# Hybrid decoder layer on eight cores: half-size first units, query units over two passes, own norm from the residual rows, stores on two queues

## The chip, the cores and the metric

The kernel runs on the 8 cores of one Trainium2 chip. Each core computes 64 of the 512 tokens of the output and repeats what all of them need. The metric is the device time in microseconds of the slowest core. TensorE (PE) multiplies, VectorE (DVE), ScalarE (ACT) and GpSimd (POOL) work elementwise, SyncE (SP) and ScalarE issue the DMAs.

## The reference

```python
h = rmsnorm(x, norm_g)                      # x: 512 x 2048, float32
proj = h @ w_in                             # 2048 x 6152
q, k, v, f_logit, z_attn, x_lru, z_lru = split(proj)
log_f = log_sigmoid(f_logit + b_f)
attn = forgetting_attention(q, k, v, log_f)  # 8 heads of 128, causal, + cumulative log_f
attn = rmsnorm(attn, attn_norm_g) * silu(z_attn)
u = causal_depthwise_conv(x_lru, conv_w, conv_b)          # width 4
lru = rg_lru(u, w_rg, b_rg, w_ig, b_ig, lru_lambda)       # h_t = a_t h_(t-1) + sqrt(1-a_t^2) i_t u_t
lru = rmsnorm(lru, lru_norm_g) * silu(z_lru)
x = x + concat(attn, lru) @ w_out
return rmsnorm(x, final_norm_g)
```

## The kernel before

All weights and x come through a ring of buffers in "units" of 128 x 1024 float32 (512 KB). The function `stream()` writes out the order of all 155 units by hand, and every engine walks this one list; SP issues the DMA of a unit when the unit that held the same buffer before has been used (`SLOT`, `BEFORE`). The first ring has 8 buffers.

- **First pass, 8 steps.** Step s has `x` unit s (two slices of 128 features by 512 tokens), `XA` unit s (recurrent input weights, first half) and two query units `Q`. ScalarE makes the high part of x (scaled by the norm's gain) and of the weight unit (L661), VectorE the low part, which is the unit less its high part (L1023 for x, L1031 for weights). TensorE then multiplies 24 times, high by high, high by low and low by high (L385 to L387), in `x_step`. The query units need no parts: `own_step` (L414) multiplies them in full float32 with `own_g`, the core's own 64 tokens of x times the gain, made by VectorE from the unit `own`. GpSimd squares every slice of x and adds the squares up for the norm (L933, L935).
- Then the forget gate's matmuls, from x kept in SBUF.
- **Second pass, 8 steps.** `XB` (second half of the recurrent weights), and the `ZL` units (gate of the recurrent group) by `own_step`. In it the convolution and the recurrence gates of the first four channel groups: `gate` on TensorE, sigmoid on ScalarE (tiles r_gate, i_gate), then `decays` and `mult_sqrt` on ScalarE, `mult_square`, `recur` and the scan `neg_c` on VectorE. TensorE needs `neg_c` at the matmul with head_of_row (L495).
- Keys and scores (`KT`, `ZA`), softmax, values (`V`, `xn`), and the output projection (`OL`, `OA`; L618), whose last units arrive at the very end.
- **Closing steps.** y gets the attention part added (L1173), is squared for the final norm, the two halves of the partition range are summed by a small matmul (L655), and both halves of y are scaled and stored by SP with four DMAs (L378).

Work that belongs between two units is hung on a unit: `after(kind, i)` of an engine runs when that engine has got four units (`AHEAD`) past unit (kind, i), `early(n)` when it comes to unit number n. Each engine is in order, so a wait in such a piece holds all that follows on that engine.

The mean square of the own tokens (`rstd_own`) comes from a tile `x_own` of 1 MB, which ScalarE loads and squares over 2048 columns. The residual rows `x_res` (512 KB) are loaded late, in the output projection. The masks own_key, cap and own_mask are VectorE's first work, behind the DMA of `param`.

## Time and profile before

| what | value |
|---|---|
| timed runs | 350.84, 330.60, 350.90 us; median 350.84 |
| the profiled execution | 332.6 us; span of its slowest core 330.9 us |
| spans of the cores | 327.1 to 330.9 us, granted clock 0.991 to 0.994 |
| TensorE busy | 306.2 us (93%) |
| weight loads busy | 211.3 us (64%) |
| VectorE, ScalarE, GpSimd busy | 161.4, 123.7, 113.7 us |
| DMA | 80.10 MB, 242 GB/s over the span |
| the chain that ended last | TensorE 80%, DMA 10%, VectorE 6% |

The span runs from the first to the last instruction of a core; the time of the execution has a little more around it. "Idle before" in a row is the time its engine stood still just ahead of the instruction, with what ended that. A DMA's "us to landing" counts from its issue.

### The profile page before, as it was taken

What the parts mean: (1) busy time and instruction counts of PE and PEld (TensorE: products, weight loads), DVE (VectorE), ACT (ScalarE), POOL (GpSimd) and SP (SyncE); (2) the same over time, 40 slices, a digit from 0 to 9 for tenths busy, and PEclk for the clock granted to TensorE, in tenths of its full rate; (3) what the DMA queues carried; (4) which work ended last, traced back from release to release, by engine and by line L of the source; (5) the groups of instructions that cost most, each with busy time, mean ns of one, the idle gap of its engine ahead of it and who ended that gap; (6) DMA issues with size and microseconds to landing.
All of it is one profiled execution on the core that took longest, in us unless ns stands there. A gap on an engine that the chain in (4) does not pass through costs nothing.

```text
span 330.9 us, 4419 instructions; the slowest of 8 cores (327.1 to 330.9 us)
## 1 busy us (share of the span) xinstructions
PE 306.2 (93%) x1758; PEld 211.3 (64%) x1758; DVE 161.4 (49%) x198; ACT 123.7 (37%) x189; POOL 113.7 (34%) x93
## 2 busy tenths in 40 slices
PE   0399989999999999999999999999999999999990
PEld 0266656664666656657768777877744888888320
DVE  0865685676946511793495213339676332210202
ACT  2242452220607339602453335351137643432001
POOL 6375597630051537892024412359100000000010
PEclk9999999999999999999999999999999999999997
DMA  5999898898646455776999657767699999999952
GB/s 157 308 338 295 265 324 205 265 299 235 182 109 192 147 169 148 198 209 200 272 301 353 241 146 212 215 208 225 175 263 304 318 323 334 316 337 317 326 188 63
DMA packets 23396, 80.10 MB, mean 242 GB/s; under 512 B 2768, under 2 KB 2896, under 8 KB 23248
## 3 DMA queue, kind: packets, MB, share of 16 engines
q1 hardware_dynamic: 22640, 77.60, 77.6%
q10 hardware_dynamic: 736, 2.22, 2.2%
q8 instruction: 14, 0.23, 0.3%
q14 instruction: 6, 0.05, 0.1%
HBM read 79.29 MB, written 0.52 MB: 241 GB/s over the span
## 4 chain that ended last, share of the span: by engine, by line
PE 80%; DMA 10%; DVE 6%; SPq 1%; ACT 1%; issue 1%; ACTq 0%
PE bank L385 14%; PE bank L414 12%; PE bank L386 12%; PE bank L387 12%; PE bank L512 8%; DMA raw_late<-in_OA 5%; PE bank L607 4%; PE bank L618 4%; PE bank L530 3%; PE bank L533 3%; PE bank L532 3%; DMA raw_ring<-in_x 3%; DMA param<-in_param 2%; DVE xT_lo L1023 1%; PE bank L452 1%; DVE u L1090 1%
## 5 line engine op out<-in xcount | busy, mean ns | idle before, releaser
L385 PE MATMUL bank<-xT_hi,w_hl_ring 128*128 128x512 f32 x128 | 52.6, 411 | 15.3 <-DVE w_hl_ring L1031 15.2
L386 PE MATMUL bank<-xT_lo,w_hl_ring 128*128 128x512 f32 x128 | 51.1, 399 | 0.0
L387 PE MATMUL bank<-xT_hi,w_hl_ring 128*128 128x512 f32 x128 | 50.9, 398 | 0.0
L385 PEld LDWEIGHTS bank<-xT_hi,w_hl_ring 128*128 128x128 f32 x128 | 24.7, 193 | 29.3 <-DVE w_hl_ring L1031 18.6
L414 PE MATMUL bank<-raw_ring,own_g 128*64 128x512 f32 x168 | 42.0, 608 | 0.0
L939 POOL TENSOR_TENSOR u_hl<-u,u_hl 128x512 fp32r<-128x512 f32 x8 | 14.3, 1787 | 70.4 <-ACT u_hl L661 70.4
L1031 DVE TENSOR_TENSOR w_hl_ring<-raw_ring,w_hl_ring 128x1024 fp32r<-128x1024 f32 x16 | 27.2, 1701 | 17.8 <-ACT w_hl_ring L661 17.7
L1023 DVE SCALAR_TENSOR_TENSOR xT_lo<-raw_ring,param,xT_hi 128x512 fp32r<-128x512 f32 x16 | 22.9, 1468 | 18.6 <-ACT xT_hi L661 18.6
L1166 DVE TENSOR_TENSOR qk_lo<-bank,qk_hi 128x512 fp32r<-128x512 f32 x16 | 11.0, 688 | 39.2 <-ACT qk_hi L661 39.2
L1001 POOL TENSOR_TENSOR y<-y,gain_out 128x512 f32<-128x512 f32 x1 | 1.3, 1275 | 83.8 <-ACT junk L661 83.8
L387 PEld LDWEIGHTS bank<-xT_hi,w_hl_ring 128*128 128x128 f32 x128 | 24.6, 192 | 5.6
L386 PEld LDWEIGHTS bank<-xT_lo,w_hl_ring 128*128 128x128 f32 x128 | 24.8, 194 | 4.9
L661 ACT ACTIVATE xT_hi<-raw_ring,param 128x512 fp32r<-128x512 f32 x16 | 10.7, 715 | 38.4 <-DMA raw_ring<-in_x 34.1
L661 ACT ACTIVATE qk_hi<-bank 128x512 fp32r<-128x512 f32 x16 | 9.6, 597 | 41.0 <-PE bank L533 37.1
L933 POOL TENSOR_TENSOR sq<-raw_ring 128x512 f32<-128x512 f32 x15 | 18.3, 1217 | 19.1 <-DMA raw_ring<-in_x 17.8
L512 PEld LDWEIGHTS bank<-q_all,raw_ring 128*128 128x128 f32 x176 | 20.7, 192 | 5.9 <-issue 5.7
L935 POOL TENSOR_TENSOR sq_sum<-sq_sum,sq 128x512 f32<-128x512 f32 x15 | 22.5, 1501 | 1.2
L512 PE MATMUL bank<-q_all,raw_ring 128*128 128x64 f32 x176 | 21.6, 276 | 0.0
L385 PE MATMUL bank<-pT_hi,xn_hl_ring 128*128 128x512 f32 (+1 forms) x64 | 21.4, 334 | 0.0
L530 PE MATMUL bank<-xT_hi,qk_hi 128*128 128x512 f32 (+1 forms) x64 | 21.1, 329 | 0.0
L387 PE MATMUL bank<-pT_hi,xn_hl_ring 128*128 128x512 f32 (+1 forms) x64 | 20.7, 323 | 0.0
L386 PE MATMUL bank<-pT_lo,xn_hl_ring 128*128 128x512 f32 (+1 forms) x64 | 20.6, 321 | 0.0
(193 smaller groups left out, 552.1 us busy)
## 6 DMA issues: line engine op xcount, KB each, us to landing
raw_ring<-in_Q SPq DMA_DIRECT2D x16, 512.0 KB, 6.8
raw_ring<-in_ZL SPq DMA_DIRECT2D x16, 512.0 KB, 6.5
raw_ring<-in_KT SPq DMA_DIRECT2D x11, 512.0 KB, 6.1
raw_ring<-in_ZA SPq DMA_DIRECT2D x10, 512.0 KB, 5.6
raw_ring<-in_x SPq DMA_DIRECT2D x8, 512.0 KB, 8.2
raw_ring<-in_XA SPq DMA_DIRECT2D x8, 512.0 KB, 8.8
raw_ring<-in_XB SPq DMA_DIRECT2D x8, 512.0 KB, 4.3
raw_ring<-in_OL SPq DMA_DIRECT2D x8, 512.0 KB, 5.0
```

Source lines behind the costliest of these rows:

```text
L385: nc.tensor.matmul(dst, a_hi, b_hi, start=start, stop=False)
L386: nc.tensor.matmul(dst, a_hi, b_lo, start=False, stop=False)
L387: return nc.tensor.matmul(dst, a_lo, b_hi, start=False, stop=stop)
L414: mm = nc.tensor.matmul(bank[rows, b, :], own_g[:, k, :], raw(n)[:, g * S:(g + 1) * S], start=k == 0, stop=k == KC - 1)
L512: mm = nc.tensor.matmul(dst[:, :, h, :], w[:, h * P:(h + 1) * P], q, start=True, stop=True)
L530: nc.tensor.matmul(dst, q1, xT_hi[:, k, 0:n], start=k == 0 and j > 0, stop=False, skip_group_check=True)
L661: return nc.scalar.activation(dst, src, f, **kw)
L933: nc.gpsimd.tensor_tensor(sq[:], src, src, ALU.mult).then_inc(sq_made, 1)
L935: nc.gpsimd.tensor_tensor(sq_sum[:], sq_sum[:], sq[:], ALU.add).then_inc(sq_added, 1)
L939: nc.gpsimd.tensor_tensor(u_hl[:, 1, :], u[:, t % GROUP, :], u_hl[:, 0, :].bitcast(F32), ALU.subtract).then_inc(u_split, 1)
L1023: ins = nc.vector.scalar_tensor_tensor(out=xT_lo[:, k, :], in0=src[:, kk * S:(kk + 1) * S], scalar=col(V_G, k), in1=xT_hi[:, k, :].bitcast ...
L1031: ins = nc.vector.tensor_tensor(lo[:, 0:cols], src[:, 0:cols], hi[:, 0:cols].bitcast(F32), ALU.subtract)
```

## The change

1. **Half-size first units.** x0 and XA0 come as two halves each, first halves first; a half is split and multiplied when it is there. VectorE's masks move behind the third step, the load of the forget-gate weights `wf` behind the head. `own` comes in the second step and TensorE meets it there.
2. **Query units over two passes.** 0, 1, 1, 1, 2, 2, 2, 3 of them in the steps of the first pass; the last four in the second pass, ahead of the `ZL` units. The turn of q (four transposes) moves from the second step of the second pass to the fifth, its copy on ScalarE behind the second decay.
3. **Own norm from the residual rows.** `x_res` is loaded in the first pass, squared over 1024 columns, and a small matmul with `pair` sums the two partition halves. `x_own` is gone, and so is the late load.
4. **Closing steps.** The second half of y is added and squared in two pieces; their sums meet in the small matmul instead of a VectorE reduction. ScalarE stores the first half of y, SP the second.

```diff
+PIECES = ((0, slice(0, S)), (1, slice(0, S // 2)), (1, slice(S // 2, S)))
+OWN_A = shares([("Q", i) for i in range(12)], (0, 1, 1, 1, 2, 2, 2, 3))
+OWN_B = shares([("Q", i) for i in range(12, 16)] + [("ZL", i) for i in range(15)], (3, 3, 3, 2, 2, 2, 2, 2))
...
     for s in range(8):
-        units += [("x", s), ("XA", s)] + [("own", 0)] * (s == 0) + [("Q", 2 * s), ("Q", 2 * s + 1)]
+        units += [("x", s), ("XA", s)] + [("own", 0)] * (s == 1) + OWN_A[s]
     for s in range(8):
-        units += [("XB", s)] + [("gA", 0)] * (s == 0) + [("ZL", 2 * s)] + [("ZL", 2 * s + 1)] * (s < 7)
+        units += [("XB", s)] + [("gA", 0)] * (s == 0) + OWN_B[s]
...
+                if n in HEAD:
+                    sp.dma_start(raw(n)[:, 0:S], args[kind][i][:, 0:S]).then_inc(head_loaded[HEAD.index(n)], 16)
+                    if n == HEAD[1]:
+                        for m in HEAD:
+                            sp.dma_start(raw(m)[:, S:UNIT], args[UNITS[m][0]][0][:, S:UNIT]
+                                         ).then_inc(raw_loaded[SLOT[m]], 16)
+                    continue
...
-            for half, ready in ((0, y_ready_act), (1, y_ready_dve)):
-                sp.wait_ge(ready, 1)
-                for g, rows in enumerate(ROWS):
-                    at = (2 * half + g) * S
-                    sp.dma_start(args["out"][:, at:at + S], y[rows, half, :]).then_inc(stored, 16)
+            sp.wait_ge(y_ready_dve, 1)
+            store(sp, 1)
...
+                    if n in HEAD:
+                        pe.wait_ge(head_lo, 2 * kk + 2)
...
+                if s == 5:
+
+                    pe.wait_ge(consts_made, 1)
+                    pe.wait_ge(own_squared, 1)
+                    nc.tensor.matmul(bank[:, 7, 0:2], pair[:], rstd_own[:].broadcast_to([P, 2]), start=True, stop=True
+                                     ).then_inc(own_summed, 1)
...
                     pe.wait_ge(f_copied, 1)
-                    pe.wait_ge(q_copied, 1)
-                    turn(zq, 7, q_turned)
...
+                if s == 4:
+
+                    pe.wait_ge(q_copied, 1)
+                    pe.wait_ge(gate_read, 2 * GROUP)
+                    turn(zq, 7, q_turned)
...
-            pe.wait_ge(y_squared, 2)
-            nc.tensor.matmul(bank[:, 6, 0:2], pair[:], ms_y[:], start=True, stop=True).then_inc(y_paired, 1)
+            for piece in range(3):
+                pe.wait_ge(y_squared, piece + 1)
+                mm = nc.tensor.matmul(bank[:, 6, 0:2], pair[:], ms_y[:, piece:piece + 1].broadcast_to([P, 2]),
+                                      start=piece == 0, stop=piece == 2)
+            mm.then_inc(y_paired, 1)
...
+            for kk in range(2):
+                half = slice(kk * S, (kk + 1) * S)
+                act.wait_ge(*((head_loaded[0], 16) if kk == 0 else (raw_loaded[SLOT[HEAD[0]]], 16)))
+                activate(xT_hi[:, kk, :], raw(HEAD[0])[:, half], ACT.Copy, scale=col(V_G, kk)).then_inc(head_hi, 1)
+                act.wait_ge(*((head_loaded[1], 16) if kk == 0 else (raw_loaded[SLOT[HEAD[1]]], 16)))
+                activate(unit_hi_lo(HEAD[1])[0][:, half], raw(HEAD[1])[:, half], ACT.Copy).then_inc(head_hi, 1)
+            act.dma_start(wf_raw[:], args["wf"]).then_inc(wf_loaded, 16)
...
-                if n == 8:
-                    act.dma_start(x_own[:], args["x_own"]).then_inc(x_own_loaded, 16)
-                if n == 16:
+                if n == 9:
+                    act.dma_start(x_res[:].rearrange("p a c -> p (a c)"), args["x_res"]).then_inc(x_own_loaded, 16)
+                if n == 15:
                     act.wait_ge(x_own_loaded, 16)
-                    activate(x_own_sq[:], x_own[:], ACT.Square, accum_out=rstd_own[:]).then_inc(own_squared, 1)
+                    activate(x_own_sq[:], x_res[:], ACT.Square, accum_out=rstd_own[:]).then_inc(own_squared, 1)
...
-                if (kind, i) == ("ZL", 1):
+                if (kind, i) == ("ZL", 7):
                     act.wait_ge(q_turned, 1)
                     activate(by_rows(q_all[:]), turned(7), ACT.Copy).then_inc(q_ready, 1)
...
+                if n == 11:
+                    nc.vector.tensor_scalar(own_key[:], key_no[:], param[:, V_POS:V_POS + 1], None, ALU.is_equal)
+                    step(nc.vector.tensor_scalar(cap[:], key_no[:], param[:, V_POS:V_POS + 1], None, ALU.is_le))
+                    nc.vector.tensor_scalar(cap[:], cap[:], -0.5, HUGE, ALU.add, ALU.mult)
...
-            step(nc.vector.reduce_sum(rstd_y[:], bank[:, 6, 0:2], AX_X))
-            nc.vector.tensor_scalar(rstd_y[:], rstd_y[:], 1.0 / D, EPS, ALU.mult, ALU.add).then_inc(y_var, 1)
+            nc.vector.tensor_scalar(rstd_y[:], bank[:, 6, 0:1], 1.0 / D, EPS, ALU.mult, ALU.add).then_inc(y_var, 1)
```

How the engines' order moves is shown at three places. VectorE at its first instructions, before (xT_lo is the low part of x, w_hl_ring that of a weight unit):

```order
L1041 TENSOR_SCALAR own_key<-key_no,param 128x128 [waits zeroed,params_loaded]
L1042 TENSOR_SCALAR cap<-key_no,param 128x128
L1043 TENSOR_SCALAR own_mask<-token_group,param 128x512 [waits dve_step]
L1045 TENSOR_SCALAR cap<-cap 128x128
L1023 SCALAR_TENSOR_TENSOR xT_lo<-raw_ring,param,xT_hi 128x512 [waits hi_ready]
L1023 SCALAR_TENSOR_TENSOR xT_lo<-raw_ring,param,xT_hi 128x512
L1031 TENSOR_TENSOR w_hl_ring<-raw_ring,w_hl_ring 128x1024 [waits hi_ready]
L1051 TENSOR_TENSOR own_g<-raw_ring,param 128x1024 [waits raw_loaded2]
```

Its first instructions now:

```order
L1095 SCALAR_TENSOR_TENSOR xT_lo<-raw_ring,param,xT_hi 128x512 [waits head_hi,zeroed,params_loaded]
L1100 TENSOR_TENSOR w_hl_ring<-raw_ring,w_hl_ring 128x512 [waits head_hi]
L1095 SCALAR_TENSOR_TENSOR xT_lo<-raw_ring,param,xT_hi 128x512 [waits head_hi]
L1100 TENSOR_TENSOR w_hl_ring<-raw_ring,w_hl_ring 128x512 [waits head_hi]
L1074 SCALAR_TENSOR_TENSOR xT_lo<-raw_ring,param,xT_hi 128x512 [waits hi_ready]
L1074 SCALAR_TENSOR_TENSOR xT_lo<-raw_ring,param,xT_hi 128x512
L1082 TENSOR_TENSOR w_hl_ring<-raw_ring,w_hl_ring 128x1024 [waits hi_ready]
L1114 TENSOR_TENSOR own_g<-raw_ring,param 128x1024 [waits raw_loaded4]
```

The masks own_key, cap and own_mask have left the place ahead of the first low parts, these come in halves of 512 columns, and own_g follows the second step's parts where it followed the first's.

SP's queue at the start, before and now (in_XA are the weights of the recurrent input, in_own the core's own tokens):

```order
L372 DMA raw_ring<-in_x 128x1024
L372 DMA raw_ring<-in_XA 128x1024
L372 DMA raw_ring<-in_own 128x1024
L372 DMA raw_ring<-in_Q 128x1024 x2
L372 DMA raw_ring<-in_x 128x1024
L372 DMA raw_ring<-in_XA 128x1024
L372 DMA raw_ring<-in_Q 128x1024
L372 DMA raw_ring<-in_Q 128x1024 [waits sq_made,lo_ready_dve]
L372 DMA raw_ring<-in_x 128x1024 [waits lo_ready_dve]
```

```order
L395 DMA raw_ring<-in_x 128x512
L395 DMA raw_ring<-in_XA 128x512
L398 DMA raw_ring<-in_x 128x512
L398 DMA raw_ring<-in_XA 128x512
L401 DMA raw_ring<-in_x 128x1024
L401 DMA raw_ring<-in_XA 128x1024
L401 DMA raw_ring<-in_own 128x1024
L401 DMA raw_ring<-in_Q 128x1024
L401 DMA raw_ring<-in_x 128x1024
L401 DMA raw_ring<-in_XA 128x1024
```

x1 and XA1 stand ahead of own and the first query unit, and one query unit, not four, stands among the first eight units.

ScalarE in the second pass, around the fourth gate and the decays of channel groups 0 to 3, before and now:

```order
L661 ACTIVATE r_gate<-bank,param 128x512 [waits gates_done]
L661 ACTIVATE i_gate<-bank,param 128x512 [waits gates_done]
L661 ACT_TABLE_LOAD [waits gate_read]
L661 ACTIVATE decay<-r_gate,neg_s_111 128x512 [waits sp_ready]
L661 ACTIVATE r_gate<-r_gate,s_110 128x512
L661 ACTIVATE decay<-r_gate,neg_s_111 128x512 [waits gate_read]
L661 ACTIVATE r_gate<-r_gate,s_110 128x512
L661 ACTIVATE decay<-r_gate,neg_s_111 128x512 [waits gate_read]
L661 ACTIVATE r_gate<-r_gate,s_110 128x512
L661 ACTIVATE w_hl_ring<-raw_ring 128x1024 [waits unit_used,raw_loaded4]
```

```order
L700 ACTIVATE r_gate<-bank,param 128x512 [waits gates_done]
L700 ACTIVATE i_gate<-bank,param 128x512 [waits gates_done]
L700 ACT_TABLE_LOAD [waits gate_read]
L700 ACTIVATE decay<-r_gate,neg_s_110 128x512 [waits sp_ready]
L700 ACTIVATE r_gate<-r_gate,s_109 128x512
L700 ACTIVATE decay<-r_gate,neg_s_110 128x512 [waits gate_read]
L700 ACTIVATE r_gate<-r_gate,s_109 128x512
L700 ACTIVATE q_all<-bank 128x4x2x64 [waits q_turned]
L700 ACTIVATE decay<-r_gate,neg_s_110 128x512 [waits gate_read]
L700 ACTIVATE r_gate<-r_gate,s_109 128x512
```

The copy into q_all, which waits for the turn of q on TensorE, now stands between the second decay and the third; before, it stood ahead of the first gate's sigmoids.

## Rows read from the trace of the kernel before

**Rows 1.** The cores: span and mean granted TensorE clock of two of the eight.
```profile
core 2: 330.9 us, clock 0.994
...
core 4: 329.4 us, clock 0.991
```

**Rows 2.** Waits of TensorE on cores 2, 3, 4: total us, times, longest.
```profile
PE bank L385 <- DVE w_hl_ring L1031: 15.2, 2, 13.8
...
PE bank L385 <- DVE w_hl_ring L1031: 15.9, 4, 11.2
...
PE bank L385 <- DVE w_hl_ring L1031: 14.9, 3, 14.3
```

**Rows 3.** The chain that ended last, core 2, opening: start us, us, what.
```profile
0.82 6.73 DMA param<-in_param
...
11.20 1.32 DVE xT_lo L1023 x2
12.53 1.15 DVE w_hl_ring L1031
13.81 0.77 PE bank L385
```

**Rows 4.** Stretches, core 2: engines busy (x instructions), PEclk, DMA share, GB/s.
```profile
2.00:5.40 3.40, 0.00 (x0) 0.00 (x0) 0.00 (x0) 1.22 (x2) 2.79 (x10) 1.00 0.71 174
16.00:32.00 16.00, 16.00 (x62) 10.35 (x61) 10.12 (x6) 4.69 (x6) 10.50 (x8) 1.00 0.99 328
300.00:318.00 18.00, 18.00 (x124) 8.81 (x124) 2.52 (x5) 3.39 (x8) 1.27 (x1) 1.00 0.99 325
```

**Rows 5.** The same chain, core 2, from the first query units on.
```profile
22.20 1.87 PE bank L414 x8
...
53.99 1.87 PE bank L414 x8
...
61.56 1.87 PE bank L414 x8
...
130.43 1.87 PE bank L414 x8
...
147.74 1.05 PE bank L495 x2
```

**Rows 6.** Timeline, core 2, second step: start us, us, engine, line, out<-in, idle before.
```profile
16.83 1.33 ACT L661 ACTIVATE xT_hi<-raw_ring,param 128x512 fp32r<-128x512 f32 x2 [5.42 <-DMA raw_ring<-in_x]
...
18.19 3.08 DVE L1023 SCALAR_TENSOR_TENSOR xT_lo<-raw_ring,param,xT_hi 128x512 fp32r<-128x512 f32 x2 [3.19 <-ACT xT_hi L661]
...
21.19 2.31 DVE L1031 TENSOR_TENSOR w_hl_ring<-raw_ring,w_hl_ring 128x1024 fp32r<-128x1024 f32 x1
```

**Rows 7.** Timeline, core 2, gates and decays in the second pass.
```profile
124.97 0.69 ACT L661 ACTIVATE i_gate<-bank,param 128x512 f32<-128x512 f32 x1
...
131.62 0.71 ACT L661 ACTIVATE decay<-r_gate,neg_s 128x512 f32<-128x512 f32 x1
...
143.41 1.18 DVE L1223 TENSOR_TENSOR_SCAN neg_c<-ones_row,bank 8x512 f32<-8x512 f32 x1
```

**Rows 8.** DMA issues: tile, queue, count, KB each, us to landing.
```profile
x_own<-in_x_own ACTq DMA_DIRECT2D x1, 1024.0 KB, 9.4
```

**Rows 9.** Timeline, core 2, the last output units and the closing steps.
```profile
311.97 7.04 PE L618 MATMUL bank<-raw_ring,mixA 128*64 128x512 f32 x32
...
319.09 1.08 PE L618 MATMUL bank<-raw_late,mixA 128*64 128x512 f32 x4
...
321.57 1.08 PE L618 MATMUL bank<-raw_late,mixA 128*64 128x512 f32 x4 [0.17 <-DMA raw_late<-in_OA]
322.70 0.75 DVE L1173 SCALAR_TENSOR_TENSOR y<-bank,rstd_A,y 128x512 f32<-128x512 f32 x1 [7.13 <-PE bank L618]
...
324.68 0.16 DVE L1338 TENSOR_REDUCE rstd_y<-bank 128x1 f32<-128x2 f32 x1 [1.23 <-PE bank L655]
...
326.24 2.46 SPq L378 DMA_DIRECT2D out<-y  x4
```

More of the change, by code:

```diff
@@ L77, with shares @@
 PT_AT = [0, 512, 1024, 896]
+def shares(units, counts):
+    at = [sum(counts[:s]) for s in range(8)]
+    return [units[a:a + n] for a, n in zip(at, counts)]
+OWN_A = shares([("Q", i) for i in range(12)], (0, 1, 1, 1, 2, 2, 2, 3))
+OWN_B = shares([("Q", i) for i in range(12, 16)] + [("ZL", i) for i in range(15)], (3, 3, 3, 2, 2, 2, 2, 2))
 def stream():
@@ L104 @@
 RING_AT = {n: r for r, n in enumerate(IN_RING)}
-LO_COUNT = {n: sum(UNITS[m][0] not in WHOLE + ("own",) for m in range(n + 1)) for n in range(len(UNITS))}
+HEAD = (AT["x", 0], AT["XA", 0])
+LO_COUNT = {n: sum(UNITS[m][0] not in WHOLE + ("own",) and m not in HEAD for m in range(n + 1))
+            for n in range(len(UNITS))}
 AT_MID = RAW
@@ L224, in hybrid_layer @@
         h_own = own("h_own", [P, NH, OWN])
+        x_res = own("x_res", [P, 2, S])
         rstd_x = own("rstd_x", [P, S])
@@ L339, in by_rows, with store @@
             return tile.rearrange("p (g b) o -> p b g o", g=2)
-        GATES_A = [("ZL", 3), ("XB", 2), ("XB", 3), ("ZL", 7)]
-        DECAYS_A = [("ZL", 7), ("XB", 4), ("ZL", 8), ("ZL", 9)]
+        GATES_A = [("ZL", 1), ("XB", 2), ("XB", 3), ("ZL", 6)]
+        DECAYS_A = [("ZL", 6), ("XB", 4), ("ZL", 7), ("ZL", 8)]
         GATES_B = {("ZA", t - 2): t for t in range(GROUP, 2 * GROUP)}
+        def store(queue, half):
+            for g, rows in enumerate(ROWS):
+                at = (2 * half + g) * S
+                queue.dma_start(args["out"][:, at:at + S], y[rows, half, :]).then_inc(stored, 16)
         block = ctx.enter_context(nc.Block())
@@ L391, in x_step @@
                 n = AT[kind, s]
-                if kind == "XA":
-                    pe.wait_ge(*lo_ready(AT["x", s]))
-                pe.wait_ge(*lo_ready(n))
+                if n not in HEAD:
+                    if kind == "XA":
+                        pe.wait_ge(*lo_ready(AT["x", s]))
+                    pe.wait_ge(*lo_ready(n))
                 hi, lo = unit_hi_lo(n)
@@ L664, in split_hi @@
                 kind, i = UNITS[n]
-                if kind in WHOLE or kind == "own":
+                if kind in WHOLE or kind == "own" or n in HEAD:
                     return
@@ L863, in after, with square_y @@
                 if kind == "OA" and i == NH + 1:
+                    act.wait_ge(A_squared, 1)
                     square_y(0)
-            def square_y(half):
-                act.wait_ge(out_added, half + 1)
-                if half:
-                    act.wait_ge(y_squared, 1)
-                else:
-                    act.wait_ge(A_squared, 1)
-                activate(junk[:], y[:, half, :], ACT.Square, accum_out=ms_y[:, half:half + 1]).then_inc(y_squared, 1)
+            def square_y(piece):
+                act.wait_ge(out_added, piece + 1)
+                half, c = PIECES[piece]
+                if piece:
+                    act.wait_ge(y_squared, piece)
+                activate(junk[:, c], y[:, half, c], ACT.Square, accum_out=ms_y[:, piece:piece + 1]
+                         ).then_inc(y_squared, 1)
             for n in range(len(UNITS) + AHEAD):
@@ L1329, in _ @@
                     after(*UNITS[n - AHEAD])
-                if n < len(UNITS) and UNITS[n][0] not in WHOLE + ("own",):
+                if n < len(UNITS) and UNITS[n][0] not in WHOLE + ("own",) and n not in HEAD:
                     lo_part(n)
```

114 lines of the change are left out of this document (64 added, 50 removed).

## The prediction

> **What bounds the kernel now.** I read the cores first: core 2 is the slowest at 330.9 us, core 4 next at 329.4, both at a granted clock above 0.99 [rows 1]. TensorE is busy 93% of the span, so what counts is where it stands still, and the list of waits says that nearly all of it is one kind, a matmul at L385 waiting for VectorE's low half of a weight unit: 15.2 us on core 2, 13.8 of it in one piece, the start [rows 2]. Core 3 starts earlier, at 11.2, and yet ends up with 15.9 in four waits [rows 2]. So the opening is bound twice: by the chain to the first matmul, and behind it by how fast units of the first pass are supplied and split. The chain shows the first part: the parameters land at 7.55; VectorE then makes masks until 11.20, the two low halves of x take 1.32, the weight unit's 1.15, and the first matmul is at 13.81 [rows 3]. After the opening TensorE works without gaps until the tail. On core 2 alone the last output units arrive too late: units start at 319.09 and 321.57, 1.24 us apiece, against 0.88 for the eight before them (7.04 for 32 records) [rows 9]. Then 8 us of closing steps and stores follow in series [rows 9].
>
> The profiled execution took 332.6 us for a span of 330.9, so 1.7 lies around it. I sum against 332.6. The median of the three timed runs is 350.84, with one of them at 330.60: the profile shows an execution like that last one, and it is such an execution that I forecast.
>
> **The change part by part.**
>
> *The head.* Today x0 and the parameters, 524 and 54 KB, share the first microseconds. By 5.40 the core has moved 3.4 x 174 = 590 KB [rows 4], but the parameters land only at 7.55 [rows 3]: some of the 16 engines finish late. With halves, the first x half, the first weight half and the parameters together are those same 578 KB, so they land between 5.4 and 7.5. From there ScalarE needs 0.7 for the x half (1.33 for two [rows 6]), VectorE 0.66 to 1.54 for its low half (1.32 for two with GpSimd idle [rows 3], 3.08 for two beside GpSimd's squares [rows 6]) and 0.6 to 1.15 for half a weight unit, and TensorE 0.13 more. The 3.6 us of masks are gone from this place. That makes the first matmul 5.4 + 2.1 = 7.5 at the earliest, 7.5 + 3.5 = 11.0 at the latest; I take 9.5, since GpSimd's first square is only some 1 us long. For VectorE beside GpSimd the row is 1.54 per low half against 0.66 alone. The Trainium skill, "GPSIMD Engine Reference", section 1 (Specifications), says that GpSimd shares SBUF interfaces with VectorE and contends with VectorE instructions that read two SBUF inputs, as these do; the trace agrees, and by that rule alone the head would cost the long price, 11.0.
>
> *What is late next.* An early start is worth only what the second and third step can follow. Today x1 is the sixth unit in the queue and ScalarE gets it at 16.83 on core 2 [rows 6]. The queue moves 328 GB/s there [rows 4], or 1.60 us per unit of 524 KB. In the new order x1 is third, so 16.83 - 4.8 = 12.0. From ScalarE's start on x1 to the end of XA1's low half is 21.19 + 2.31 - 16.83 = 6.7 us [rows 6], so XA1 is ready at 18.7. TensorE arrives at 9.5 plus the first step, 22.20 - 13.81 = 8.4 (its first matmuls run at a slower pace) [rows 3, 5]: 17.9. It waits 0.8. Next VectorE makes own_g (1.2 alone, 2.3 contended, by the weight-unit rows [rows 3, 6]), x2's low halves (3.08) and XA2's (1.2 to 2.3): ready at 24.2 to 26.4. TensorE arrives at 18.7 + 5.70 for a step [rows 5] + 0.94 for Q0 (1.87 for two [rows 5]) = 25.3. I take a start of XA2 at 25.7, near the middle of 25.3 and the late end. The work before it is 8.4 + 5.7 + 0.94 = 15.0, so the idle time is 10.7, not 9.5. The masks now fall between XA3 and x5 on VectorE: their 3.6 us [rows 3] in two lots, in steps of 6.6 that already hold 5.4 of low halves [rows 6]; I add 0.3 for the step where they don't fit. Idle in the opening: 11.0 in place of 15.2 on core 2, **4.2 saved** (bounds 1.7 and 6.7).
>
> *Moved query units.* Q units are the same matmuls, 0.94 each, before or after the forget-gate block. The first pass of 8 steps asks for 12 of them in place of 16 and for 512 KB of x_res in place of 1 MB of x_own: five units less, 8 us of queue, which is why later waits of this pass (1.4 on core 2 [rows 2]) go. The second pass gets four units a step in its first three, 2.1 MB in 8.5 us or 247 GB/s, below the 328 of [rows 4]. Cost 0, hidden by that room; if it were gone, 1.6 us a unit.
>
> *The turn of q moves to the fifth step of the second pass.* TensorE waits there for all eight gate reads. The last read ends at 125.66 [rows 7], the step's matmuls at 130.43 [rows 5]: 4.8 us of room. ScalarE is in order: the copy of q now stands between the second and third decay, so it waits for the turn until about 131.0, copies 0.6, and queued behind are decays 2 and 3, XB6's high part, four square roots, XB7's high part. The last decay starts at 131.62 today [rows 7]; it would start near 133.9, 2.3 later. That delay goes on to neg_c on VectorE, ended at 144.59 [rows 7] and wanted by TensorE at 147.74 [rows 5]: 3.1 us of room, 0.4 more since the turn itself sits there too. Cost 0, bounds 0 and 2.
>
> *Own norm.* Square over 1024 columns instead of 2048: off the path. x_res is sent for when ScalarE has split x3, the tenth unit, near 12.0 + 7 x 1.6 = 23, and lands by 33 at the 9.4 of x_own [rows 8]. ScalarE stands at it from about 29 and is free again at 34; queued behind it is x5, whose load waits for Q1's use at 32, so nobody waits. TensorE gets one small pair of matmuls more, 0.3 (0 to 0.4). **0.3 lost.**
>
> *x_res leaves the late phase.* The queue is full there, 325 GB/s [rows 4], so half a megabyte less is 1.6 us. Only core 2 waits: its last three units at the pace of 0.88 would end 322.65 - 1.1 [rows 9]. **1.1 saved** on core 2 (0 to 1.1), nothing on the others.
>
> *The tail.* The last addition, the square and the pair sum stand in series from 322.70 to 324.68 [rows 9]. In two pieces the second addition lies beside the first square, but a piece costs more than half and the second square waits for the first one's sum, so I take 0 (-0.3 to +0.3). One small reduction of 0.16 with its semaphore goes [rows 9]: **0.1 saved** net. Four stores are issued one after another in 2.46 [rows 9]; with two on ScalarE the last issue is 1.2 earlier, and the four transfers bunch: **1.1 saved** (0.6 to 1.3).
>
> Sum, core 2: 4.2 - 0.3 + 1.1 + 0.1 + 1.1 = 6.2, span 324.7. Core 4: idle 14.9 [rows 2] becomes 11.0, so 3.9 - 0.3 + 1.2 = 4.8 off 329.4, span 324.6. Both are the slowest, and the time is 324.7 + 1.7 = **326.4 us**, 1.9% below.
>
> **The rivals.**
>
> *The supply follows fully.* If GpSimd is out of VectorE's way more often, the low halves cost 1.32 in place of 3.08 a unit [rows 3, 6] and XA1 and XA2 are ready before TensorE. Then idle is 8.5 to 9.5: 2 us less, 324.2. For it: GpSimd is busy in 10.50 of 16 us here [rows 4], so a third of the time is free of it. Against it: it starts on x when VectorE does.
>
> *The supply eats the start.* Core 3 started 2.6 us before core 2 and gave all of it back in three further waits [rows 2]. If the halves move in packets half as long at the same time apiece, the units behind them come up to 2.5 us later, and the masks, now inside a full step, add up to 1: idle 13.5 to 14, only 3.4 saved: 329.2. Against it: five units less in the queue.
>
> *Slower: the turn of q blocks ScalarE and TensorE.* Place: the fifth step of the second pass. TensorE stands for the eighth gate read and nothing else can pass it. It costs nothing up to 4.8 us of lateness there and each microsecond beyond is paid in full; the gain of 6.2 is lost beyond 11 us: say 13 late, 334.6. For it: every engine is in order here. Against it: the gates' reads keep their places behind the gates, and the first copy of q has two stages of time.
>
> *It doesn't do what it says.* If the head stays tied to the last parameter packet and the two store queues share one issue path, only 2 us are left: 330.6.
>
> **How the numbers follow.** Forecast 326.4 with its own range 324.5 to 328.3: 0.50. Full supply, 324.2: 0.23. Supply eats the start, 329.2: 0.20. No effect, 330.6: 0.04. Slower, 334.6: 0.03. A range of 323.0 to 329.8 leaves out the last two and the outer parts of the second and third, under 2 in 10. Two per cent, about what a measurement of this kernel can tell from no change, is 6.6 us, a line at 326.0: all of the second case and some four tenths of the first lie below: 0.44 faster, 0.53 within, 0.03 slower.
>
> **What the profile after would show.** The first matmul at 8 to 11 us and the wait list's total for low halves of weight units near 11; waits at the second and third step of about 1 us each; none at the fifth; x1 on ScalarE near 12. The q copy between decays, 2 us of ScalarE waiting for the turn, neg_c ending about 2 us later against its reader, and no wait at head_of_row's matmul. Late units on core 2 at 0.88. Stores: two rows of two, 1.2 long. The forecast is wrong if the waits of the second and third step are absent or above 2 us each, or if a new wait shows in the second pass.

## The result, and the profile after

The changed kernel took 326.31 and 326.77 us, against 330.60 for the kernel before: the ratio is 0.988, with a 95% interval of 0.986 to 0.990. Executions in which the cores of one die were held at a lower granted clock (here 338.95 and 375.37, which lift the plain median to 332.86, and three of the kernel before near 350) are left out of every comparison in this text. So the change saves 1.2%. That rests on a single time of the kernel before; the repetition below, with more executions, gives 330.78 against 326.68, 4.1 us. The forecast 326.4 meets the time, but as 1.9% off 332.6; the saving it claimed, 6.2, is too large by 2.1.

The profiled execution took 326.77 us. Its cores, span and granted clock, in place of [rows 1]:

```profile
core 2: 325.0 us, clock 0.994
core 3: 322.7 us, clock 0.994
core 4: 324.3 us, clock 0.992
...
core 6: 325.0 us, clock 0.993
```

Waits of TensorE on core 2, in place of [rows 2] (total us, times, longest):

```profile
PE bank L411 <- DVE w_hl_ring L1100: 10.4, 1, 10.4
PE bank L411 <- DVE w_hl_ring L1082: 1.6, 2, 1.0
PE bank L692 <- ACT junk L700: 1.0, 2, 0.8
PE bank L411 <- issue: 0.8, 1, 0.8
PE bank L411 <- ACT r_gate L700: 0.4, 1, 0.4
```

The start is at 10.4 instead of 13.8, and two later waits of 1.0 and 0.65 stand where the prediction put them, at the second and third step; cores 0, 4 and 6 have only one, 0.6. No wait came with the turn of q. The opening as a timeline, core 2, ScalarE and VectorE, in place of [rows 3, 6]:

```profile
6.96 0.72 ACT L700 ACTIVATE xT_hi<-raw_ring,param 128x512 fp32r<-128x512 f32 x1 [3.80 <-DMA param<-in_param]
7.82 0.75 DVE L1095 SCALAR_TENSOR_TENSOR xT_lo<-raw_ring,param,xT_hi 128x512 fp32r<-128x512 f32 x1 [7.82 <-ACT xT_hi L700]
9.01 0.63 ACT L700 ACTIVATE w_hl_ring<-raw_ring 128x512 fp32r<-128x512 f32 x1 [1.32 <-DMA raw_ring<-in_XA]
9.67 0.69 DVE L1100 TENSOR_TENSOR w_hl_ring<-raw_ring,w_hl_ring 128x512 fp32r<-128x512 f32 x1 [1.09 <-ACT w_hl_ring L700]
...
13.42 3.22 DVE L1074 SCALAR_TENSOR_TENSOR xT_lo<-raw_ring,param,xT_hi 128x512 fp32r<-128x512 f32 x2
16.57 2.06 DVE L1082 TENSOR_TENSOR w_hl_ring<-raw_ring,w_hl_ring 128x1024 fp32r<-128x1024 f32 x1
18.55 2.30 DVE L1114 TENSOR_TENSOR own_g<-raw_ring,param 128x1024 f32<-128x1024 f32 x1
20.77 3.22 DVE L1074 SCALAR_TENSOR_TENSOR xT_lo<-raw_ring,param,xT_hi 128x512 fp32r<-128x512 f32 x2
23.91 2.06 DVE L1082 TENSOR_TENSOR w_hl_ring<-raw_ring,w_hl_ring 128x1024 fp32r<-128x1024 f32 x1
```

The first matmul waits for the first weight half, which is there at 9.0, not for the parameters. From 10.4 on VectorE works without a pause, as the stretches show, core 2, in place of [rows 4]:

```profile
16.00:32.00 16.00, 14.39 (x63) 10.41 (x63) 16.00 (x11) 6.36 (x10) 14.97 (x10) 1.00 0.95 315
300.00:318.00 18.00, 17.41 (x89) 6.05 (x84) 3.38 (x7) 2.44 (x8) 1.27 (x1) 1.00 0.59 212
```

VectorE is busy for 16.00 of 16 us (10.12 before) and GpSimd for 14.97 (10.50). In the late stretch the DMA share fell from 0.99 to 0.59. Part of that is only that the kernel is 4.5 us further on there; core 2 of the kernel before, 4.5 us later:

```profile
304.50:322.50 18.00, 17.59 (x86) 5.46 (x82) 2.52 (x5) 2.10 (x6) 1.27 (x1) 1.00 0.77 260
```

So at the same place in the program the share went from 0.77 to 0.59. The second pass and the tail on core 2, in place of [rows 7, 9]:

```profile
125.08 0.60 ACT L700 ACTIVATE q_all<-bank 128x512 f32<-128x512 f32 x1 [1.33 <-PE bank L450]
...
127.75 0.71 ACT L700 ACTIVATE decay<-r_gate,neg_s 128x512 f32<-128x512 f32 x1
...
139.54 1.18 DVE L1288 TENSOR_TENSOR_SCAN neg_c<-ones_row,bank 8x512 f32<-8x512 f32 x1
...
142.29 1.12 PE L531 MATMUL bank<-neg_c,head_of_row 8*128 8x512 f32 x2
...
310.33 0.75 DVE L1237 SCALAR_TENSOR_TENSOR y<-bank,rstd_A,y 128x512 f32<-128x512 f32 x1 [4.78 <-PE bank L654]
...
314.35 2.75 PE L654 MATMUL bank<-raw_late,mixA 128*64 128x512 f32 x12
317.14 0.88 DVE L1237 SCALAR_TENSOR_TENSOR y<-bank,rstd_A,y 128x256 f32<-128x256 f32 x2 [6.06 <-PE bank L654]
...
320.62 1.18 ACTq L367 DMA_DIRECT2D out<-y  x2
320.65 1.42 SPq L367 DMA_DIRECT2D out<-y  x2
```

**A yardstick.** Subtract the first matmul's start from the span. In the changed kernel this gives 314.35 to 314.59 on all eight cores, and 314.46 to 314.62 in a second execution. In each pair of neighbours (0 and 1, 2 and 3, and so on) one core starts near 8 and the other near 10, so the late starters set the time. In the kernel before, the starts lie at 11.2 to 14.3 and the difference at 314.3 to 318.1: early starters wait later, and all end within 4 us. This difference shows what a part is worth after the start.

That it is so constant has a reason. The waits after the start are not the same on all cores: 0.6 us on core 6, 1.9 on core 3. But on core 6 the first 14 matmuls after the very first come 0.43 us apart, on core 3 the first 7, and later ones 0.22 apart, all at a granted clock of 1.00 (2.4 GHz) in the profile. What the slow ones cost above that later pace (3.0 and 1.6 us) and the waits add up to 3.3 to 3.6 on each of the eight cores. VectorE's chain sets this sum: the low half of the third step's weight unit is ready 15.6 after the start on core 2 (23.91 + 2.06 - 10.41), and 15.5 to 15.6 on the seven others.

### The profile page after: what moved, and what is told of

Read it like the earlier page. It is cut to its first block, busy times and chain, and to the rows that moved or that the text cites. A ratio compares the mean times of both kernels' runs of the same rounds, so it can differ in the third digit from the quotient of the medians.

```text
span 325.0 us, 4439 instructions; the slowest of 8 cores (322.1 to 325.0 us)
## 1 busy us (share of the span) xinstructions
PE 305.0 (94%) x1764; PEld 211.9 (65%) x1764; DVE 165.8 (51%) x199; ACT 123.4 (38%) x192; POOL 121.6 (37%) x93
## 4 chain that ended last, share of the span: by engine, by line
PE 87%; DVE 7%; DMA 2%; ACT 1%; issue 1%; SPq 0%; ACTq 0%
PE bank L411 14%; PE bank L443 13%; PE bank L413 12%; PE bank L412 12%; PE bank L654 9%; PE bank L548 9%; PE bank L643 5%; PE bank L566 3%; PE bank L569 3%; PE bank L568 3%; DMA raw_ring<-in_x 2%; DVE xT_lo L1074 2%; DVE w_hl_ring L1082 1%; PE bank L487 1%; DVE u L1153 1%; PE bank L488 1%
## 5 line engine op out<-in xcount | busy, mean ns | idle before, releaser
L411 PE MATMUL bank<-xT_hi,w_hl_ring 128*128 128x512 f32 x128 | 52.1, 407 | 12.0 <-DVE w_hl_ring L1100 10.4
L990 POOL TENSOR_TENSOR u_hl<-u,u_hl 128x512 fp32r<-128x512 f32 x8 | 16.8, 2094 | 70.4 <-ACT u_hl L700 70.4
L411 PEld LDWEIGHTS bank<-xT_hi,w_hl_ring 128*128 128x128 f32 x128 | 24.4, 191 | 25.5 <-DVE w_hl_ring L1100 10.4
L443 PE MATMUL bank<-raw_ring,own_g 128*64 128x512 f32 x164 | 40.7, 608 | 0.0
L1082 DVE TENSOR_TENSOR w_hl_ring<-raw_ring,w_hl_ring 128x1024 fp32r<-128x1024 f32 x15 | 25.2, 1682 | 22.4 <-ACT w_hl_ring L700 22.4
L984 POOL TENSOR_TENSOR sq<-raw_ring 128x512 f32<-128x512 f32 x15 | 22.6, 1507 | 5.3 <-DMA raw_ring<-in_x 3.5
L986 POOL TENSOR_TENSOR sq_sum<-sq_sum,sq 128x512 f32<-128x512 f32 x15 | 23.8, 1586 | 1.2
L1074 DVE SCALAR_TENSOR_TENSOR xT_lo<-raw_ring,param,xT_hi 128x512 fp32r<-128x512 f32 x14 | 20.7, 1514 | 4.5 <-ACT xT_hi L700 4.5
L700 ACT ACTIVATE w_hl_ring<-raw_ring 128x1024 fp32r<-128x1024 f32 (+1 forms) x17 | 17.1, 1003 | 12.3 <-DMA raw_ring<-in_XB 6.4
L700 ACT ACTIVATE G<-bank,param 128x512 f32<-128x512 f32 x16 | 11.0, 687 | 27.7 <-PE bank L413 27.7
```

Of the source, the lines that this page charges most:

```text
L411: nc.tensor.matmul(dst, a_hi, b_hi, start=start, stop=False)
L443: mm = nc.tensor.matmul(bank[rows, b, :], own_g[:, k, :], raw(n)[:, g * S:(g + 1) * S], start=k == 0, stop=k == KC - 1)
L700: return nc.scalar.activation(dst, src, f, **kw)
L984: nc.gpsimd.tensor_tensor(sq[:], src, src, ALU.mult).then_inc(sq_made, 1)
L986: nc.gpsimd.tensor_tensor(sq_sum[:], sq_sum[:], sq[:], ALU.add).then_inc(sq_added, 1)
L1074: ins = nc.vector.scalar_tensor_tensor(out=xT_lo[:, k, :], in0=src[:, kk * S:(kk + 1) * S], scalar=col(V_G, k), in1=xT_hi[:, k, :].bitcast ...
```

## The experiments

The runs stand in three groups of four, each on another chip and beside runs of the kernel before. That one's median was 330.78 in the first group, 331.96 in the second and 331.65 in the third, so times of different groups differ by up to 1.2 us for no reason that is in the kernels. The changed kernel itself was timed in the first group; where a run of another group is held against it, the yardstick is the better witness.

**The changed kernel again.**

> The changed kernel itself, once more against the kernel before. Theory 1, the sum was right and its base was not: the changed kernel takes 326.3 to 327.0 again, and the kernel before takes 330.6 in most undisturbed executions, its 332.6 with a late tail on one core being the exception; ratio 0.986 to 0.989. Rival: the ratio moves with the chip, the kernel before being at 332 here and the ratio 0.981 to 0.984. In the profile: first matmul at 8 to 10.5, waits at the second and third step of 0.6 to 1.2 each.

Measured: 326.68 (326.57 to 327.69), ratio 0.9888 (0.9872 to 0.9903), spans 322.2 to 325.0. The result repeats.

**The head as whole units** (`HEAD` emptied, its two loops run zero times; ScalarE sends for `wf` behind its first unit):

```diff
-HEAD = (AT["x", 0], AT["XA", 0])
+HEAD = ()
```

> The changed kernel with whole first units. Theory 1: the first matmul comes 1.0 to 1.8 us later, but VectorE makes its first low parts beside less of GpSimd's squaring and the waits at the second and third step shrink, so 0.3 to 1.2 us above the changed kernel. Rival, halves are worth their full lead: 1.5 to 2.5 us above. Second rival, halves cost as much as they give: within 0.3.

Measured: 329.15 (328.45 to 329.42), 2.5 slower. Starts are at 11.8 to 14.1, with no later wait; the waits on core 3:

```profile
PE bank L411 <- DVE w_hl_ring L1081: 13.9, 1, 13.9
```

Late starters lose 3.5 at the start and win back 0.7 to 1.2 (yardstick 313.3 to 313.8). So the halves bring 2.5, not the 3.5 by which they start TensorE earlier.

**The masks back ahead of the first low half.**

```diff
+            nc.vector.tensor_scalar(own_key[:], key_no[:], param[:, V_POS:V_POS + 1], None, ALU.is_equal)
+            step(nc.vector.tensor_scalar(cap[:], key_no[:], param[:, V_POS:V_POS + 1], None, ALU.is_le))
+            nc.vector.tensor_scalar(own_mask[:], token_group[:], param[:, V_CORE:V_CORE + 1], None, ALU.is_equal
+                                    ).then_inc(masks_made, 1)
+            nc.vector.tensor_scalar(cap[:], cap[:], -0.5, HUGE, ALU.add, ALU.mult)
             for kk in range(2):
                 half = slice(kk * S, (kk + 1) * S)
...
```

The same four instructions leave their later places.

> The changed kernel with VectorE's masks back ahead of the first low parts. Theory 1, VectorE's work is what bounds the opening: the first matmul comes 1.5 to 2 us later (12 on the slow cores), the masks no longer stand in steps 3 and 4, and the time is 1.0 to 2.0 us above the changed kernel. Rival, the masks were the main gain as the prediction had it: 3 us or more above. Second rival, the landing of the first weight half sets the start and hides the masks: within 0.5.

Measured: 327.85 (327.44 to 330.88), 1.2 slower, within the range of theory 1, with starts up to 11.2. The masks cost far less than 3.6 at this place. On core 2 they take 1.8 us (7.07 to 8.84) where they took 3.5 in the kernel before, and most of that is hidden, as the weight half comes late anyway: its low half begins at 9.50, against 9.67 in the changed kernel. What is lost is lost there, since GpSimd's second square now begins just ahead of it. GpSimd and VectorE on core 2:

```profile
9.44 1.04 POOL L984 TENSOR_TENSOR sq<-raw_ring 128x512 f32<-128x512 f32 x1 [1.46 <-DMA raw_ring<-in_x]
9.50 1.53 DVE L1105 TENSOR_TENSOR w_hl_ring<-raw_ring,w_hl_ring 128x512 fp32r<-128x512 f32 x1
```

The low half takes 1.53 instead of 0.69.

**All four stores on SP.**

```diff
+            sp.wait_ge(y_ready_act, 1)
+            store(sp, 0)
             sp.wait_ge(y_ready_dve, 1)
             store(sp, 1)
...
-            act.wait_ge(y_ready_act, 1)
-            store(act, 0)
```

> The changed kernel with all four stores issued by SP. By the prediction's term 1.1 us above the changed kernel (0.6 to 1.3). Rival, the transfers set the end and not their issue: within 0.3.

Measured: 327.03, 327.32 and 327.71, some 0.6 above the changed kernel. The traces give less: from the first store's issue to the end of the span it is 4.55 to 4.83 on the eight cores, against 4.23 to 4.44 with two queues; the yardstick rises from 314.5 to 314.8 on seven cores. (On core 6, which waits 2.6 in the opening and has 12 slow matmuls besides, it is 316.9.) The rest of the 0.6 is that the late cores 1 and 7 start at 10.8 here, not at 10.4. Core 7, to be held against the last two rows of the tail above:

```profile
320.97 2.42 SPq L367 DMA_DIRECT2D out<-y  x4
```

The issue ends 1.0 earlier on two queues, and the end of the span comes only 0.3 earlier.

**The kernel before, a second trace.**

> The kernel before, unchanged, for a second trace. Theory A, that the profiled execution on which the sum was made was one of the slow tail of ordinary executions: span of the slowest core 328.2 to 329.4, time 330.2 to 331.2, and no core waits for the second addends of its last output units (or only some 0.2 us), where core 2 had lost 1.1. Opening wait lists within 14.3 to 15.9 as before. Rival B, that core 2 always loses that 1.1 and the timed executions are shorter for another reason: a core with late units starting over 1.0 us apart again, at a span near 330.9.

Measured: the profiled execution has spans of 326.9 to 329.4 and took 331.13, as theory A had it. But its ten executions lie between 331.13 and 333.37 (median 332.13), four of them at 332.8 or more: on this chip 332.6 is nothing out of the ordinary, while on that of the first group all nine lie between 330.41 and 331.44. The opening's wait lists are 12.6 to 15.3, lower than expected on some cores. And late units are there again, on core 7, the slowest:

```profile
317.63 1.08 PE L618 MATMUL bank<-raw_late,mixA 128*64 128x512 f32 x4
318.87 1.08 PE L618 MATMUL bank<-raw_late,mixA 128*64 128x512 f32 x4 [0.15 <-DMA raw_late<-in_OA]
320.12 1.08 PE L618 MATMUL bank<-raw_late,mixA 128*64 128x512 f32 x4 [0.18 <-DMA raw_late<-in_OA]
```

From the addition of the first half of y to that of the second it is 6.81 on a core with no such wait, 7.81 on this core, 7.16 on core 3, and 7.88 on core 2 of the first trace. Without these units core 7 would end at 328.4, and core 3 at 328.7, but core 1 still at 329.0. So here the wait costs the kernel 0.4, not 1.0.

**The own norm from x_own, x_res late.** The load in the first pass is `x_own` again, squared over 2048 columns without the pair matmul, and `x_res` is asked for in the late phase:

```diff
-                    act.dma_start(x_res[:].rearrange("p a c -> p (a c)"), args["x_res"]).then_inc(x_own_loaded, 16)
+                    act.dma_start(x_own[:], args["x_own"]).then_inc(x_own_loaded, 16)
...
+                    act.dma_start(x_res[:].rearrange("p a c -> p (a c)"), args["x_res"]).then_inc(late_loaded, 16)
```

> The changed kernel with one part undone: the square of the own norm is taken over x_own again (1 MB in the first pass, ScalarE over 2048 columns, no small pair of matmuls), and x_res is loaded again in the late phase, on the full queue. Theory A, that x_res in the late phase costs only on a core that happens to run late there: 326.7 to 327.3, within 0.6 of the changed kernel, and the third wait of the first pass no longer than now. Rival B, that the 1.1 us of the prediction is real on the slowest core: 327.8 or more, with late units over 1.0 us apart on some core. Rival C, that the half megabyte more in the first pass starves it: waits for low halves in the first pass after the third step, 1 us or more in sum, and 328 or more.

Measured: 326.91, 327.05, 327.51, 329.39, 329.93 (median 327.5). Six of the eight cores keep the yardstick within 314.4 to 314.6. Core 2 has a late unit (6.81 becomes 7.37). Core 6 waited 2.2 at one early step, and its granted clock then fell (stretches, the third figure from the end):

```profile
22.00:26.00 4.00, 3.18 (x14) 1.68 (x12) 4.00 (x3) 2.23 (x4) 3.78 (x3) 1.00 0.92 356
26.00:30.00 4.00, 2.58 (x6) 2.12 (x7) 4.00 (x3) 2.52 (x4) 3.64 (x3) 0.67 0.83 227
30.00:34.00 4.00, 4.00 (x17) 3.26 (x17) 4.00 (x5) 0.07 (x1) 3.77 (x3) 0.90 0.92 337
```

0.33 and 0.10 of 4 us each are 1.7 us lost beside the wait. Theory A holds for the cores without that wait; rival C, more waits in the first pass, is not excluded, as one core shows one. Two of its five executions were some 2.4 longer than the rest, the profiled one among them; for the other the cause stays open.

**The second half of y in one piece.**

```diff
-PIECES = ((0, slice(0, S)), (1, slice(0, S // 2)), (1, slice(S // 2, S)))
+PIECES = ((0, slice(0, S)), (1, slice(0, S)))
...
```

The third addition, square and small matmul go with it.

> The changed kernel with the second half of y in one piece again: one addition of 512 columns, one square, pair sums of two columns. The prediction has this part at 0 (between -0.3 and +0.3) and 0.1 for the reduction, which stays out here too. Theory A: 326.4 to 327.0, no difference. Rival B, that the pieces shorten the series, as addition and square of 256 columns lie beside each other: 0.3 to 0.5 more, 327.0 to 327.3, with about 1.15 from the start of the last addition to the end of the square in place of what the profile of the changed kernel has, 1.54.

Measured: 327.25 (326.57 to 327.58). The yardstick is the same, 314.34 to 314.59. From the second addition to the first store one piece takes 3.35, two take 3.48, and the kernel before took 3.54: dropping the reduction saves 0.19 and the second piece gives 0.13 of it back.

**Squares of x by ScalarE**, GpSimd only adds:

```diff
+                activate(sq[k % 2][:], raw(AT["x", k // 2])[:, (k % 2) * S:(k % 2 + 1) * S], ACT.Square
+                         ).then_inc(sq_made, 1)
...
-                nc.gpsimd.tensor_tensor(sq[:], src, src, ALU.mult).then_inc(sq_made, 1)
...
```

> The changed kernel with the squares of x for the norm made by ScalarE (16 of 512 columns, into two buffers in turn) in place of GpSimd, which only adds them now, 15 additions. The theory is that the opening is bound by VectorE working beside GpSimd: then VectorE's low halves of x take less than the 3.2 us for two, nearer 2.2, the wait of the second and third step (1.6 on core 2) goes, and the time is 0.5 to 2 below the changed kernel, 324.7 to 326.2. Rival: ScalarE, which has the high halves to make ahead of VectorE's low ones, becomes the one that is waited for, as the squares add 0.6 us each on it: then waits at the second step stay or grow, 326.7 to 329.

Measured: 326.29 to 331.00, median 327.65. The low halves fell, those of x1 below what was expected; VectorE, core 2, to be held against the opening's rows above:

```profile
10.73 1.42 DVE L1076 SCALAR_TENSOR_TENSOR xT_lo<-raw_ring,param,xT_hi 128x512 fp32r<-128x512 f32 x2 [1.46 <-ACT xT_hi L700]
13.00 1.37 DVE L1084 TENSOR_TENSOR w_hl_ring<-raw_ring,w_hl_ring 128x1024 fp32r<-128x1024 f32 x1 [0.85 <-ACT w_hl_ring L700]
```

Beside GpSimd's additions the two low halves of x2 still take 2.46, and those of its weight unit 2.31. Four cores have a yardstick of 313.5 to 313.9, a gain of about 0.8. But x2 now comes too late: ScalarE waits 3.5 for it on core 2 and 4.4 on core 1, where TensorE then waits 1.9, and its clock falls for 1.7 more. Core 4 waits 2.9 in the late phase and loses 3.4 to the clock. In sum nothing is gained.

**Fewer transfers at the start.**

```diff
+                if n == 2:
+                    sp.wait_ge(head_loaded[1], 16)
```

> The changed kernel, with SyncE waiting for the first weight half before it issues the third unit (x1) and all that follow; only the four halves and the parameters are asked for at first. In every trace so far one core of each pair of neighbours (0 and 1, 2 and 3, 4 and 5, 6 and 7) starts near 8 and the other near 10.2, and in all eight cores of the changed kernel the span is the first matmul's start plus 314.4 to 314.6. Theory A, that the late core's first halves share the transfer engines with what is queued behind them on both cores: the late start falls to 8.5 to 9.5, and the time by 1 to 2, 324.9 to 325.8, if x1 does not come too late. Rival B, that x1 now comes late, as it is asked for at 6 to 7 in place of 2.7 and needs some 3 to 5 more: a wait of 1 to 3 at the second step, and a time of 326.7 to 329. Rival C, that the pair's difference is in the first packets themselves: starts as before.

Measured: 331.68 (329.15 to 333.25), all of the change's gain gone. The first weight half does come earlier, but the late cores start no sooner, at 10.0 to 10.7. ScalarE and VectorE on core 6:

```profile
7.49 0.61 ACT L702 ACTIVATE w_hl_ring<-raw_ring 128x512 fp32r<-128x512 f32 x1
...
8.39 1.53 DVE L1102 TENSOR_TENSOR w_hl_ring<-raw_ring,w_hl_ring 128x512 fp32r<-128x512 f32 x1
```

The weight half reaches ScalarE at 7.49 instead of 9.0, but its low half now runs beside GpSimd's second square and takes 1.53 instead of 0.69, behind parameters that land at 6.9. Rival B then costs the most: this core waits 4.8 at one step, and its clock falls for 3.4 more.

**A needless microsecond or two at the third step.**

```diff
+                if n == AT["XA", 2]:
+                    for _ in range(2):
+                        step(nc.vector.tensor_scalar(own_mask[:], token_group[:], param[:, V_CORE:V_CORE + 1], None,
+                                                     ALU.is_equal))
```

> The changed kernel with two needless comparisons of 512 columns (0.5 to 1.26 us each) on VectorE ahead of the low half of the third step's weight unit; nothing else waits for them. It prices one microsecond of lateness there. Theory A, that the first pass is one chain behind VectorE: all of the 1.0 to 2.5 us shows in the third step's wait and in the span, 327.7 to 329.2. Theory B adds what two traces showed (a core whose wait there was 2.2, another's 1.9, had a granted clock of 0.67 to 0.90 for the 8 us after and lost 1.7 more): where the wait passes some 1.9, the span grows by 1.7 more, 329.5 to 331. Rival C, that VectorE has room there: no change, 326.7.

Measured: 331.94, 5.3 slower by the medians (of two groups), and 2.7 to 5.3 by the yardstick. The longest wait is 3.2 on seven cores, 2.1 on the eighth. Core 7:

```profile
26.00:30.00 4.00, 1.15 (x3) 0.99 (x4) 3.97 (x3) 2.07 (x3) 3.63 (x4) 0.70 1.01 308
30.00:34.00 4.00, 4.00 (x11) 3.14 (x10) 4.00 (x4) 2.28 (x4) 3.78 (x3) 0.50 0.76 287
34.00:38.00 4.00, 4.00 (x17) 2.42 (x16) 3.96 (x6) 0.14 (x2) 3.78 (x3) 0.94 0.03 7
```

Theory B holds in kind, though 331.94 is beyond its range. In the second stretch the clock is at 0.50, the lower of its two levels (1.2 GHz), throughout. The added wait of some 2.5 shows in full, and the clock's fall adds 1.7 on five cores, 3.4 on two, and nothing on core 5, which has the same wait of 3.2.

**own and the first query unit one step later.**

```diff
-OWN_A = shares([("Q", i) for i in range(12)], (0, 1, 1, 1, 2, 2, 2, 3))
+OWN_A = shares([("Q", i) for i in range(12)], (0, 0, 1, 2, 2, 2, 2, 3))
-        units += [("x", s), ("XA", s)] + [("own", 0)] * (s == 1) + OWN_A[s]
+        units += [("x", s), ("XA", s)] + [("own", 0)] * (s == 2) + OWN_A[s]
```

> The changed kernel with own and the first query unit one step later (third step, query units by step 0, 0, 1, 2, 2, 2, 2, 3). VectorE's own_g (2.3 us) and a megabyte of the queue leave the way of the third step. The first two steps hold 0.94 us less work of TensorE before XA2. Theory: VectorE, busy without a pause from 10.4 to 46 us, is the bound, so XA2's low half is ready 2.3 earlier and its wait (0.65 on core 2) goes even with TensorE 0.94 earlier: 325.8 to 326.5. Rival: own_g only falls into the fourth step and the wait moves there: 326.7 to 327.5.

Measured: 327.57 (327.12 to 328.11), ratio 0.9879. Six cores keep the yardstick (314.3 to 314.5); on cores 0 and 5 it is 315.5, with three waits, the longest (1.5) at the fifth step. The rival was right in kind: the wait moves to later steps.

**Both together: own later, squares by ScalarE.**

> own and the first query unit one step later, as in the run before this one, and the squares of x by ScalarE in place of GpSimd. With the squares alone VectorE's low halves fell to 1.42 and 1.38 a unit where GpSimd was still, and then ScalarE waited 3.5 to 4.4 us for x2. With 1 MB less ahead of x2 in the queue it comes some 3 us sooner. Theory: no wait for a low half after the start is over 0.3 us, span = start + 313.5, and 325.0 to 325.8 as the best of all. Rival: starting earlier in all later phases, the late phase's loads (queue full from 240 us on) make it give back part, as on one core with the squares alone (2.9 us): 326 to 328.

Measured: 325.83 (325.69 to 328.00), ratio 0.9842 (0.9819 to 0.9864), the fastest of all, and 1.7 below the run with own later, in the same group. That the changed kernel's interval, 0.9872 to 0.9903, lies above it is no proof by itself: the run with one piece, whose yardstick is the changed kernel's, has 0.9845 in its group. The traces decide. Waits on core 5, the slowest at 324.0:

```profile
PE bank L411 <- DVE w_hl_ring L1102: 10.5, 1, 10.5
```

After its start no core waits for a low half, and the yardstick is 312.6 to 313.6, on every core below the 314.35 to 314.62 of the changed kernel: 1.5 less on the average. Neither edit alone gained time: with the squares moved x2 came too late, with own later VectorE stayed too slow. The theory holds; by the medians, of two groups, it is 0.9. One execution of five, at 328.00, is in the rival's range, and its cause stays open.

## Why the prediction was right or wrong

**What failed: the size of the saving, 6.2 in place of 4.1.** Of the 2.1 too much the base carries 1.8 (332.6 against 330.8), and the term of the stores 0.8; the opening gave 0.6 more than its term and takes some of that back. That 326.4 is so near the measured time is therefore in part luck.

*The base.* The prediction summed on core 2 of one execution of 332.6, and called it an execution like the 330.60 of the timed ones. It wasn't. On core 2 itself the total nearly came true, 330.9 to 325.0, or 5.9:

- up to the first addition for y, 314.82 to 310.33 [rows 9 have the units around it]: 4.5 saved, where 4.2 - 0.3 was predicted;
- late units: that addition to the next, 7.88 to 6.81: 1.1 saved, as predicted;
- additions, square, reduction: 3.54 to 3.48: 0.06 in place of 0.1;
- stores to the end: 4.66 to 4.38: 0.3 in place of 1.1.

The first of these is not what it seems. Idle time on core 2 fell by 3.2 (15.2 to 12.0), not by 4.2; the rest is a term that the prediction doesn't have. The slow first matmuls, 0.43 us apart, were 13 after the very first in the kernel before and are 8 now, which is 1.0. What is left of the 4.5, 0.3, stays open, and the 0.3 that the own norm was to cost isn't seen.

But core 2 began with a yardstick of 317.1, where the other late starters of the two traces have 314.3 to 315.4. With such a base, core 1 of the second trace (start 14.0, span 329.0), the change brings 3.6 at the start and 0.4 after it, 4.0 in all. The prediction's own sum for core 4, 4.8 off 329.4, had the better base: with 0.3 for the stores in place of 1.1 it gives 4.0. The slowest core of one execution can carry bad luck that the others don't have: here 1.1 for its late units, and in the opening waits of 1.4 and slow matmuls of 2.8 where core 1 of the same trace has 0.6 and 2.4.

*The stores.* 1.1 (0.6 to 1.3) measured 0.3 by the traces. The step that failed took the end of the issue, 1.0 to 1.2 earlier, for the end of the transfers.

**The head: 9.5 predicted, 9.8 to 10.5 measured** on the late starters, 7.8 to 8.4 on the early ones, all inside 7.5 to 11.0. The sum over bytes missed that of the two first halves the weight's lands 2 us after the parameters (9.0 against 7.0 on core 2). In the microsecond from 3 to 4, core 3 moved 252 GB/s and core 2, its neighbour, 55; in the other three pairs too the early starter moved more. That the two cores of a pair share the memory's bandwidth is what the Trainium skill states ("HBM Reference", Specifications (TRN2)); the rows agree that one is served first, while no run here shows that memory is the cause.

**What is late next.** Waits of 1.0 and 0.65 were predicted as 0.8 and 0.4, and the opening's idle time on core 2 came to 12.0 in place of 11.0, on core 6 to 11.0. The prediction's sign of being wrong, a wait absent at one of the two steps, is there on cores 0, 4 and 6: on these the slow first matmuls last longer and take the wait's place. "The supply eats the start" was right in kind: with whole units 0.7 to 1.2 of 3.5 come back. "The supply follows fully" failed, as GpSimd is beside VectorE for 14.97 of 16 us. The squares on ScalarE confirm the cause: the two low halves of x1 took 1.42 without GpSimd, 3.22 with it. The long price for the head, 11.0, was not paid: on core 2 its two low halves took 0.75 and 0.69, as GpSimd's first square was all but over (7.90) when the one began at 7.82, and its second square began 0.06 behind the other.

**Query units, turn of q.** No new wait is in the second pass. ScalarE waited 1.33 for the turn, predicted 2. neg_c ends at 140.72, 3.9 earlier than before, and its reader comes 5.4 earlier: it lost 1.6 of its room, predicted 2.3, and 1.6 is left. The slower rival fell.

**Own norm and x_res.** x_res is worth up to 1.1 on a late core, but only 0.4 to the kernel in the second trace. The 0.3 of the own norm isn't visible: the yardstick is the same with and without it.

**Pieces.** 0.1 predicted net, 0.06 measured.

The parts undone one by one cost 2.5 (halves), 1.2 (masks) and 0.3 to 0.6 (stores), in sum 4.0 to 4.3, which is about the whole 4.1. These kernels overlap in what they touch, and the sum leaves out the own norm and the pieces, whose runs lie 0.8 and 0.6 above the changed kernel, but in the group in which the kernel before is 1.2 higher too. So the sum is a check, not a proof. The moved query units were not undone by themselves, and their share stays open.

## What to carry to other kernels

Take the base of a sum from several cores and executions: subtract the start from the span on each, and use a typical late core, not the slowest one of a single trace. When the start moves forward, price the next supplier at its contended pace, and expect the waits to come back at the next two steps. Two edits that each clear one of two nearly equal bounds should be tried together; neither alone gained time here.

## What the hardware showed unexpectedly

- A wait of TensorE near the opening costs only itself while it is short: waits of 0.6 to 1.6 left the granted clock at 1.00. After single waits of 1.9 to 2.2 it fell for a few microseconds on four cores, 1.7 us lost each, and stayed up on a fifth. After 3.2 it cost 1.7 or 3.4, or on one core nothing.
- The first 7 to 14 matmuls of the changed kernel after the very first come 0.43 us apart, later ones 0.22, at a granted clock of 1.00 in the profile. How many there are changes from core to core and is worth up to 1.4 us, but not where the next supplier is the bound: then the wait behind them shrinks by as much.
- In two traces each of the kernel before and of the changed one, one core of each pair of neighbours starts 1.6 to 2.7 us after the other, and it isn't always the same one.
- VectorE beside GpSimd: a low half of 512 columns of a weight unit took 0.69 alone and 1.53 to 1.77 beside it. GpSimd with additions alone still slows it at times (3.48 for two low halves of x in the last kernel). In these rows the one that begins second pays: with the masks in front GpSimd's square began 0.06 ahead and took 1.04, VectorE's low half 1.53; in the changed kernel, also on core 2, VectorE began at 9.67 and took 0.69, and the square behind it:

```profile
9.73 1.53 POOL L984 TENSOR_TENSOR sq<-raw_ring 128x512 f32<-128x512 f32 x1 [1.82 <-DMA raw_ring<-in_x]
```
